# Routing and cells of the dense expert blocks built during the prompt's rows; gathered rows moved beside the dense products

## Chip, cores and metric

One core of one Trainium2 chip. The metric is device microseconds of one launch, the median of the runs; the profile is of one more execution.

## The reference, cut to what matters

One trunk layer over 640 tokens of width 1024: a prompt block of 128 and four blocks of 128 latent tokens. After a mixer, the channel mixer is a product-key expert layer (PEER) with 16384 experts, 8 heads and 16 experts a head:

```
q = (hf @ w_q).reshape(T, 8, 2, 128)
s = einsum('thpd,hpkd->thpk', q, sub_keys)
v1, i1 = top_k(s[:, :, 0], 16);  v2, i2 = top_k(s[:, :, 1], 16)
cand = v1[..., :, None] + v2[..., None, :]            # 256 pairs a head
top_s, pos = top_k(cand, 16);  idx = i1 * 128 + i2 at pos
gates = softmax(top_s)
out[t] = sum_k gates[t, k] * gelu(x[t] . u_tab[idx[t, k]]) * v_tab[idx[t, k]]
```

Each token so uses 128 of the experts. The layer's output is scaled, added to the residual and normalised.

## The kernel before

All data are float32. Engines are programmed by hand, with semaphores: SyncE (SP) issues plain DMAs, GpSimd (POOL) the gathers, ScalarE (ACT) copies out of PSUM and applies functions, VectorE (DVE) does top-16, dots and sums, TensorE (PE) the products. Each engine works through its own list in order.

The five token blocks get their experts in three ways. The prompt's block and latent blocks 0 and 1 (`NG = 2`, the *gathered* blocks) fetch rows: for expert k of all 128 tokens one indirect DMA brings 128 rows of `peer_u` (4 KB each) into one slot, DVE takes 128 dot products, ACT a GELU, and a second gather brings the rows of `peer_v`. For latent blocks 2 and 3 (`ND = 2`, the *dense* blocks) all 16384 experts are computed: 64 pairs of 128-expert tiles (`NPAIR`), each with a product with U, a GELU, a product with the tokens' gates per expert, and a product with V.

The layer runs in three stages.

1. *The prompt's loop* (DVE L1446, PE L1884, ACT L906, POOL L677 on): 16 steps of 8 experts of the prompt. In a step DVE takes eight dots (`prompt_dots`, L1426), multiplies GELU and gate (L1467) and adds the last finished group of rows from PSUM (`prompt_sum`, L1437). ACT makes a diagonal matrix from each weight (L914), with which PE adds the 128x1024 V rows (`prompt_row`, L1872). Beside that the four latent blocks are routed: PE makes one query product (L1892) and one block of scores (L1899) a step, ACT copies them out, and DVE works on one head of four blocks in two steps: `best_eight` and `next_eight` over the halves (L1330 to L1344), the sums of pairs (`all_pairs`, L1357), top-16 over those, and two `pick` passes each of three 128x1024 instructions (L1363 to L1367).
2. *The build of the cells* (DVE L1541, PE L1922, ACT L953): first the exponential and normalisation of all gates, transposes of keys and gates of the dense blocks (L1916, L1919) and the final scaling of the prompt. Then for each of 256 dense tokens DVE makes two 128x128 hot matrices (L1546, L1547; a ring of eight pairs), PE multiplies them into a 128x128 table of gates by expert (L1927), ACT copies each group of four tokens into a stage (L959), and SP stores eight chunks of 2 MB in DRAM (`cells`). Between two groups DVE does one *row step* of the gathered blocks (`row_work`): one dot (L1499) and, 16 rows behind, one sum (L1516). There are 272 row steps (`ROWS + TOPK`); POOL's gathers (L701) have five slots each for U and V.
3. *The dense products* (DVE L1552, PE L1945, ACT L966): a pair p is `before_gelu(p + 2)` (L1939), the wait for the activation product of DVE (L1560), and the product with V (L1953). SP keeps three tiles of U and V ahead, 1 MB each, and one 1 MB load of cells per four pairs. DVE works off the other 208 row steps, some three a pair.

Of the kernel before, what the change touches and what calls it, by code (L numbers as in the profile page):

```python
# [51 lines left out]
GSPAN = 8  # L52
PSLOTS = 6
# [84 lines left out]
def build_trunk_layer(nc, io):  # L138

    ctx = ExitStack()  # L140
    with ctx:
# [128 lines left out]
        sc = [seg(DA, i * D, D, "p (b a n) -> p b a n", b=NL, a=2) for i in range(2)]  # L270

        topv = seg(TA, 4608, 128, "p (q a k) -> p q a k", q=4, a=2)
        topi = seg(TA, 4736, 128, "p (q a k) -> p q a k", q=4, a=2).bitcast(U32)
        topif = seg(TA, 4864, 128, "p (q a k) -> p q a k", q=4, a=2)
        pairv = seg(TA, 4992, 64, "p (q k) -> p q k", q=4)
        pairp = seg(TA, 5056, 64).bitcast(U32)
        posa = seg(TA, 5120, 64).bitcast(U32)
        posb = seg(TA, 5184, 64).bitcast(U32)
        posaf = seg(TA, 5248, 64)
        posbf = seg(TA, 5312, 64)  # L280
        psel = [seg(TA, 5376 + 64 * i, 64, "p (q k) -> p q k", q=4) for i in range(2)]
        key = [m.rearrange(pat) for m, pat in ((rope[:, :, :, :], "p a b c -> p (a b c)"), (mask[:, :, :], "p h n -> p (h n)"))]
        keyb = [k.rearrange("p (b h k) -> p b h k", b=NL, h=PH) for k in key]
        gsum = seg(TA, 5504, 32)
        grec = seg(TA, 5536, 32)
        cand = seg(DA, 2 * D, D, "p (q i j) -> p q i j", q=4, i=16)
        onehot = seg(RA, 5120, D)
# [8 lines left out]
        IDX = seg(RA, 13056, NG * P, "p (b h k) -> p b h k", b=NG, h=PH).bitcast(U32)  # L296
        GATE = seg(RA, 13568, 512, "p (b h k) -> p b h k", b=NL, h=PH)
# [11 lines left out]
        keyT = [seg(RA, 14080 + 256 * i, ND * P) for i in range(3)]  # L309
# [3 lines left out]
        junku = seg(TA, 5 * D, D)  # L313
        diag = [seg(DA, 4096 + i * P, P) for i in range(DSLOTS)]
# [118 lines left out]
        lat_order = [("q", 0)]  # L433
        for i in range(NQ + 1):
            lat_order += [("q", i + 1)] if i + 1 < NQ else []
            lat_order += [("s", i)] if i < NQ else []
            lat_order += [("pv", i - 1, 0), ("pv", i - 1, 1)] if i >= 1 else []
        lat_ticket = {name: T_LAT + t for t, name in enumerate(lat_order)}

        def t_q(i):  # L440
            return lat_ticket["q", i]

        def t_s(i):
            return lat_ticket["s", i]

        def t_pv(i, j):
            return lat_ticket["pv", i, j]

        T_PEER = T_LAT + len(lat_order)
# [16 lines left out]
        def readout(eng, t):  # L466
# [12 lines left out]
            psum_ready""".split()  # L479
# [70 lines left out]
        def _(sp):  # L550
# [10 lines left out]
            sp.wait_ge(s["topk_done"], PH)  # L561
            for c in range(2):
                sp.dma_start(gt2[c], io["mod_scratch"][c:c + 1, 5 * D:6 * D].to_broadcast([P, D])).then_inc(s["mod3_loaded"], 16)
            sp.dma_start(fing, io["final_g"].to_broadcast([P, D])).then_inc(s["mod3_loaded"], 16)

            def load_utile(p):
                if p >= 3:
                    sp.wait_ge(s["pre_filled"], p - 2)
                sp.dma_start(utile[p % 3], io["peer_ut"][p, :, :].rearrange("q (a k e) -> q a k e", a=2, k=KD)).then_inc(
                    utile_full[p % 3], 16)  # L570

            def load_vtile(p):
                if p >= 3:
                    sp.wait_ge(s["v_used"], p - 2)
                sp.dma_start(vtile[p % 3], io["peer_v"][p * 2 * P:(p + 1) * 2 * P, :].rearrange("(a q) d -> q a d", a=2)).then_inc(
                    vtile_full[p % 3], 16)
# [8 lines left out]
            sp.wait_ge(s["pair_ready"], PH)  # L585
            sp.wait_ge(s["pu_used"], P)
            sp.wait_ge(s["pv_used"], P)
# [12 lines left out]
            load_gtile(1)  # L600
            for p in range(NPAIR):
# [4 lines left out]
                if p + 3 < NPAIR:  # L606
                    load_vtile(p + 3)
            for n, b in enumerate((0, 1, 2, 3, 4)):
# [7 lines left out]
        def _(g):  # L616
# [53 lines left out]

            g.wait_ge(s["prompt_topk"], 1)
# [22 lines left out]
            g.wait_ge(s["pair_ready"], PH)  # L694
            g.wait_ge(s["pu_used"], P)
            for what, n in row_steps(0, ROWS + TOPK):
                rows = urow if what == "dot" else vrow
                if n >= RSLOTS:
                    g.wait_ge(s["urow_used"] if what == "dot" else s["vrow_used"], n - RSLOTS + 1)
                at = IDX[:, n // P, n % P // TOPK, n % TOPK:n % TOPK + 1]  # L700
# [1300 lines left out]
```

## Time and profile before

| | us |
|---|---|
| median of 3 runs (2382.0 to 2384.28) | 2382.33 |
| the profiled execution | 2387.16 |
| its span, first to last instruction | 2385.3 |
| DVE busy | 1565.3 |
| PE busy | 2032.9 |
| POOL busy | 937.1 |
| ACT busy | 277.4 |

Busy shares are means over stages with different limits; a stage is read from the windows and timelines. PE's clock has two levels, 1.2 and 2.4 GHz; the profile gives the granted one as a share of the upper. A share over 1.0 of the DMA engines means that packets overlap.

### The profile page before, as it was taken

The numbers are of one execution on the slowest core, as the hardware profiler recorded it, in microseconds if no ns is written. First come the engines' busy times: TensorE is split into PE (matmuls) and PEld (weight loads), VectorE is DVE, ScalarE is ACT, GpSimd is POOL, SyncE is SP. The second block draws the span as 40 slices with busy tenths as digits, with TensorE's granted clock in tenths as the row PEclk, the third lists the DMA queues.
The fourth block names the chain that finished last, engine by engine and source line by source line (L and its number), as shares of the span: only waits on it lengthen the run. The fifth ranks groups of instructions, "written<-read, shape, count | busy, mean of one in ns | idle before, by whom it ended". The sixth has DMA issues, their size and how long they took to land.

```text
span 2385.3 us, 19492 instructions
## 1 busy us (share of the span) xinstructions
PE 2032.9 (85%) x6566; PEld 1190.3 (50%) x6566; DVE 1565.3 (66%) x3418; ACT 277.4 (12%) x604; POOL 937.1 (39%) x811
## 2 busy tenths in 40 slices
PE   6999898668887998998565557999999999999996
PEld 2443654223643443443254445566666666666663
DVE  1485522674157999999899994646655555665545
ACT  2101221101112211111121110000000000000000
POOL 1000000000002767767356664545555555555531
PEclk9999998889898999999755558999999999999998
DMA  7145311002615999998688889999999999999983
GB/s 277 58 176 193 120 36 36 0 0 96 209 61 171 339 356 374 342 345 320 228 297 318 307 310 360 408 383 408 409 408 408 408 395 393 388 409 409 408 324 133
DMA packets 192754, 657.24 MB, mean 276 GB/s; under 512 B 16143, under 2 KB 32730, under 8 KB 183120
## 3 DMA queue, kind: packets, MB, share of 16 engines
q0 software_dynamic: 114672, 418.94, 46.9%
q1 hardware_dynamic: 77984, 237.06, 26.1%
q8 instruction: 53, 0.87, 0.1%
q14 instruction: 45, 0.37, 0.0%
HBM read 635.97 MB, written 19.97 MB: 275 GB/s over the span
## 4 chain that ended last, share of the span: by engine, by line
PE 37%; DVE 28%; DMA 9%; issue 2%; ACT 1%; SPq 0%; DVEq 0%; ACTq 0%; PEldq 0%
PE bank L1939 16%; PE bank L1953 15%; DMA W<-in_peer_ut 8%; PE bank L1588 4%; DVE RA L1426 4%; DVE RA L1499 3%; DVE HA L1547 3%; DVE TA L1516 2%; DVE W L1426 2%; DVE HA L1546 2%; DVE TA L1333 1%; DVE TA L1344 1%; DVE DA L1336 1%; PE bank L1844 1%; DVE TA L1341 1%
## 5 line engine op out<-in xcount | busy, mean ns | idle before, releaser
L701 POOL DMA_INDIRECT RA<-in_peer_u,RA x256 | 379.5, 1482 | 435.2 <-DVE sml L1499 380.5
L1939 PE MATMUL bank<-RA,W 128*128 128x256 f32 x2048 | 462.3, 385 | 37.6 <-DMA W<-in_peer_ut 37.5
L1939 PEld LDWEIGHTS bank<-RA,W 128*128 128x128 f32 x2048 | 394.0, 193 | 124.0 <-issue 36.6
L1953 PE MATMUL bank<-W,HA 128*128 128x512 f32 x1024 | 449.6, 592 | 0.0
L1516 DVE SCALAR_TENSOR_TENSOR TA<-RA,row_gates,TA 128x1024 f32<-128x1024 f32 x254 | 327.1, 1288 | 1.7
L1499 DVE CUSTOM_DVE_ANT_0 RA<-RA,HA 128x1024 f32<-128x1024 f32 x256 | 311.9, 1218 | 0.1
L1953 PEld LDWEIGHTS bank<-W,HA 128*128 128x128 f32 x1024 | 194.6, 190 | 218.5 <-issue 215.3
L701 POOL DMA_INDIRECT RA<-in_peer_v,RA x256 | 249.3, 974 | 118.9 <-issue 77.1
L1927 PE MATMUL bank<-HA 128*128 128x128 f32 x512 | 138.5, 452 | 116.8 <-DVE HA L1547 116.8
L1927 PEld LDWEIGHTS bank<-HA 128*128 128x128 f32 x512 | 119.7, 312 | 135.7 <-DVE HA L1547 126.9
L682 POOL DMA_INDIRECT RA<-in_peer_u,RA x86 | 103.4, 1202 | 206.6 <-DVE RA L1380 121.5
L1588 PE MATMUL bank<-W,HA 128*128 128x512 f32 x320 | 141.2, 602 | 5.3 <-ACT HA L747 5.3
L1892 PE MATMUL bank<-RA,W 128*128 128x512 f32 x240 | 124.8, 617 | 3.9 <-PE bank L1872 3.9
L659 POOL DMA_DIRECT2D TA<-in_hy_norm_g x1 | 0.6, 560 | 277.3 <-DVE HA L1267 277.3
L1560 DVE TENSOR_TENSOR HA<-DA 128x512 f32<-128x512 f32 x21 | 14.6, 694 | 140.4 <-PE bank L1953 116.3
L1588 PE MATMUL bank<-HA,W 128*128 128x128 f32 (+1 forms) x384 | 106.6, 436 | 0.0
L1426 DVE CUSTOM_DVE_ANT_0 RA<-RA,HA 128x1024 f32<-128x1024 f32 x86 | 102.1, 1223 | 2.5 <-DMA RA<-in_peer_u,RA 1.4
L1872 PE MATMUL bank<-DA 128*128 128x512 f32 x176 | 85.8, 618 | 20.7 <-ACT DA L914 10.2
L1588 PEld LDWEIGHTS bank<-W,HA 128*128 128x128 f32 x320 | 61.2, 193 | 82.9 <-issue 77.5
L1560 DVE TENSOR_TENSOR HA<-DA,TA 128x512 f32<-128x512 f32 x22 | 15.2, 693 | 132.1 <-PE bank L1953 132.1
L1588 PE MATMUL bank<-W,TA 128*128 128x512 f32 x160 | 80.3, 666 | 13.3 <-ACT TA L711 12.5
L1872 PE MATMUL bank<-W,DA 128*128 128x512 f32 x168 | 80.9, 610 | 12.0 <-DVEq L1441 5.6
(300 smaller groups left out, 2304.9 us busy)
## 6 DMA issues: line engine op xcount, KB each, us to landing
W<-in_peer_ut SPq DMA_DIRECT2D x64, 1024.0 KB, 12.3
W<-in_peer_v SPq DMA_DIRECT2D x64, 1024.0 KB, 9.0
W<-in_w_ada SPq DMA_DIRECT2D x12, 2048.0 KB, 9.3
W<-in_peer_wq SPq DMA_DIRECT2D x8, 2048.0 KB, 11.2
cells<-W SPq DMA_DIRECT2D x8, 2048.0 KB, 9.5
W<-in_w_in SPq DMA_DIRECT2D x7, 2048.0 KB, 13.0
W<-in_w_out SPq DMA_DIRECT2D x4, 2048.0 KB, 9.0
DA<-cells SPq DMA_DIRECT2D x8, 1024.0 KB, 20.4
```

What stands on the lines that cost most here:

```text
L682: g.indirect_dma_start(out=pu[n % PSLOTS], out_offset=None, in_=io["peer_u"], in_offset=bass.IndirectOffsetOnAxis(ap=IDXP[:, n // TOPK, n ...
L701: g.indirect_dma_start(out=rows[n % RSLOTS], out_offset=None, in_=io["peer_u" if what == "dot" else "peer_v"], in_offset=bass.IndirectOffs ...
L1426: V.tensor_tensor_reduce(out=pu[n % PSLOTS], in0=pu[n % PSLOTS], in1=H2[:, 0, :], scale=1.0, scalar=0.0, op0=ALU.mult, op1=ALU.add, accum_ ...
L1499: V.tensor_tensor_reduce(out=urow[n % RSLOTS], in0=urow[n % RSLOTS], in1=H2[:, 1 + n // P, :], scale=1.0, scalar=0.0, op0=ALU.mult, op1=AL ...
L1516: V.scalar_tensor_tensor(acc, v, w, acc, ALU.mult, ALU.add).then_inc(s["vrow_used"], 1)
L1547: V.tensor_scalar(hot2[i], iota[:, :], keyT[1][:, t:t + 1], keyT[2][:, t:t + 1], ALU.is_equal, ALU.mult).then_inc(s["hot_ready"], 1)
L1588: ins = MM(out, l, r, start=(i == 0), stop=(i == len(pairs) - 1))
L1872: ins = MM(ps[:, :], diag[n % DSLOTS], pv[n % PSLOTS][:, j * 512:(j + 1) * 512], start=(k == 0), stop=(k == PSTEP - 1))
L1892: ins = MM(ps[:, :], w[:, k, c], h2T[:, k, 1:NB, :], start=(k == 0), stop=(k == KD - 1))
L1927: MM(bank[4 + g % 4][:, t % 4 * P:(t % 4 + 1) * P], hot2[t % 8], hot1[t % 8], start=True, stop=True).then_inc(s["cell_filled"], 1)
L1939: ins = MM(ps[:, a * ND * P:(a + 1) * ND * P], utile[p % 3][:, a, k, :], h2T[:, k, 1 + NG:NB, :], start=(k == 0), stop=(k == KD - 1))
L1953: ins = MM(bank[2 * b + j][:, :], act_w[p % 2][:, a, b * P:(b + 1) * P], vtile[p % 3][:, a, j * 512:(j + 1) * 512], start=(p == 0 and a == ...
```

## The change

- Routing of the dense blocks alone is done in the prompt's loop: `dense_slice` works on two heads of two blocks at a time, in five slices over two steps, in steps 2 to 9. PE makes two query products and two blocks of scores a step in steps 0 to 7; ACT copies the scores of the gathered blocks into the area of the residual X, which POOL first spills to DRAM (`x1`).
- The cells are built in steps 10 to 16 of the same loop (`STEPS = 17`): some nine groups of four tokens a step, between the dots on DVE (`hot_group`) and between the rows on PE (`cell_group`) and ACT (`cells_out`).
- The routing of the gathered blocks is done beside the dense products: five slices (`row_slice`) per two heads, over pairs 0 to 2, 4 to 8, 9 to 13 and 14 to 18; exponential and normalisation follow at pairs 3, 9, 14 and 19. All 272 row steps come after that: none before pair 4, three a pair in pairs 4 to 18, then five a pair. Rows go by 16 experts of one block, then of the other.
- SP loads the first tiles of U and V before the last cells are stored. X comes back from DRAM at pair 32, and the prompt's final scaling is done at pair 50.

```diff
...
-        BUILD_ROWS = [(g, g + 1) for g in range(NPAIR)]
-        left = ROWS + TOPK - NPAIR
-        DENSE_ROWS = [(NPAIR + left * p // NPAIR, NPAIR + left * (p + 1) // NPAIR) for p in range(NPAIR)]
+        def row_place(n):
+            c = n // TOPK
+            return c % 2, c // 2 * TOPK + n % TOPK
+        def row_share(p):
+            early = 3 * (min(p, 19) - 4)
+            if p <= 4:
+                return 0
+            return early + (ROWS + TOPK - 45) * max(p - 19, 0) // (NPAIR - 19)
+        DENSE_ROWS = [(row_share(p), row_share(p + 1)) for p in range(NPAIR)]
...
+        def step_heads(s):
+            return range(2 * s, 2 * s + 2) if s < NQ // 2 else ()
+        def step_cells(s):
+            n = STEPS - CELL_STEP
+            i = s - CELL_STEP
+            return range(NPAIR * i // n, NPAIR * (i + 1) // n) if i >= 0 else ()
+        def step_slices(s):
+            j, half = (s - 2) // 2, s % 2
+            return [(j, k) for k in ((2, 3, 4) if half else (0, 1))] if 2 <= s < 10 else []
+        def pair_slices(p):
+            if p < 3:
+                return [(0, k) for k in ((0, 1), (2, 3), (4,))[p]]
+            j, k = (p + 1) // 5, (p + 1) % 5
+            return [(j, k)] if 1 <= j < 4 else []
@@ SP @@
-            load_utile(2)
-            load_vtile(2)
             for c in range(NCHUNK):
                 sp.wait_ge(s["stage_filled"], (c + 1) * (TCHUNK // 4))
                 sp.dma_start(io["cells"][c], ...)
+                if c == NCHUNK - 2:
+                    sp.wait_ge(s["pu_used"], P)
+                    load_utile(0)
+                    sp.wait_ge(s["pv_used"], P)
+                    load_vtile(0)
             sp.wait_ge(stage_stored[0], 16 * (NCHUNK // 2))
-            load_utile(0)
-            load_vtile(0)
-            sp.wait_ge(stage_stored[1], 16 * (NCHUNK // 2))
             load_utile(1)
             load_vtile(1)
+            sp.wait_ge(stage_stored[1], 16 * (NCHUNK // 2))
             load_gtile(0)
+            load_utile(2)
+            load_vtile(2)
             load_gtile(1)
...
+                if p == NPAIR // 2:
+                    sp.wait_ge(s["gates_ready"], 5)
+                    sp.dma_start(XF, io["x1"]).then_inc(s["x_back"], 16)
@@ POOL @@
+            for b in range(NB):
+                g.wait_ge(s["x1_ready"], b + 1)
+                g.dma_start(io["x1"][:, b * D:(b + 1) * D], X[:, b, :]).then_inc(s["x_spilled"], 16)
@@ ACT @@
+            act.wait_ge(s["x_spilled"], 16 * NB)
+            def queries_out(i):
+                act.wait_ge(s["q_filled"], i + 1)
+                if i >= 2:
+                    act.wait_ge(s["s_filled"], i - 1)
+                A.copy(qTl[i % 2], bank[4 + i % 2][:, :]).then_inc(s["q_read"], 1)
+            def scores_out(i):
+                j, hh, half = i // 4, i // 2 % 2, i % 2
+                if i % 4 == 0 and j >= 2:
+                    act.wait_ge(s["topk_done"], j - 1)
+                act.wait_ge(s["s_filled"], i + 1)
...
+            def cells_out(g):
...
+                act.wait_ge(s["cell_filled"], 4 * (g + 1))
...
+                A.copy(stage[c % 2][:, :, t:t + 4], bank[4 + g % 4][:, :]...).then_inc(s["stage_filled"], 1)
@@ ACT, one step of the loop @@
+                if st == CELL_STEP:
+                    expert_exp(GATED, 4)
...
+                for k in range(PSTEP):
+                    if cells and k == PSTEP // 2:
+                        prompt_gelu(st)
+                    if st >= 1:
+                        n = (st - 1) * PSTEP + k
...
+                        A.activation(diag[n % DSLOTS], ident[:, :], ACT.Copy, scale=pwgt[:, n:n + 1])...
+                    if heads and k % 4 == 1:
+                        scores_out(heads[k // 4])
+                    if heads and k % 4 == 3 and heads[k // 4] + 1 < NQ:
+                        queries_out(heads[k // 4] + 1)
+                    for g in cells[len(cells) * k // PSTEP:len(cells) * (k + 1) // PSTEP]:
+                        cells_out(g)
...
+                if not cells:
+                    prompt_gelu(st)
@@ DVE @@
+            def route(R, S, k, sel):
+                if k == 0:
+                    best_eight(*halves(R, S))
+                elif k == 1:
+                    next_eight(*halves(R, S))
+                elif k == 2:
+                    all_pairs(R)
+                    best_eight(*pairs(R))
+                elif k == 3:
+                    next_eight(*pairs(R))
+                    first_keys(R, sel)
...
+            def dense_slice(j, k):
...
+                if k == 0:
+                    dve.wait_ge(s["s_read"], 4 * j + 4)
+                if k < 4:
+                    route(route_p, S, k, keyb[0][:, :, cols])
+                else:
+                    pick(route_p, 1, keyb[1][:, :, cols])
+                    dve.sem_inc(s["topk_done"], 1)
+                    shift_gates(route_p, ..., "pair_ready")
...
+            def hot_group(g):
+                for t in range(4 * g, 4 * g + 4):
+                    i = t % 8
+                    if t >= 8:
+                        dve.wait_ge(s["cell_filled"], t - 7)
...
@@ DVE, one step of the loop @@
+                if st < NQ:
+                    prompt_dots(st, range(0, 3))
+                if st >= 2:
+                    prompt_sum(st - 2)
...
+                for j, k in slices[:1]:
+                    dense_slice(j, k)
+                for g in cells[:len(cells) // 2]:
+                    hot_group(g)
+                if st < NQ:
+                    prompt_dots(st, range(3, 6))
+                if st == 0:
+                    next_eight(*pairs(route_p))
+                    prompt_experts(1)
+                for j, k in slices[1:]:
+                    dense_slice(j, k)
+                if st < NQ:
+                    prompt_dots(st, range(6, 8))
...
+                    dve.wait_ge(s["pgelu_ready"], st + 1)
+                    V.tensor_tensor(pwgt[:, c], ...)
...
+                for g in cells[len(cells) // 2:]:
+                    hot_group(g)
@@ DVE, a dense pair, after the activation product @@
+                for j, k in pair_slices(p):
+                    row_slice(j, k)
+                if p in EXPERT_PAIR:
+                    j = EXPERT_PAIR.index(p)
+                    dve.wait_ge(s["exp_done"], 2 + j)
+                    normalize(route_g, GATEG[:, :, 32 * j:32 * j + 32]..., 2 + j)
...
                 row_work(*DENSE_ROWS[p])
@@ PE @@
+            def scores(i):
+                pe.wait_ge(s["q_read"], i + 1)
...
+            def cell_group(g):
+                if g >= 4:
+                    pe.wait_ge(s["stage_filled"], g - 3)
+                for t in range(4 * g, 4 * g + 4):
+                    pe.wait_ge(s["hot_ready"], t + 1)
+                    MM(bank[4 + g % 4]..., hot2[t % 8], hot1[t % 8], start=True, stop=True).then_inc(s["cell_filled"], 1)
@@ PE, one step of the loop @@
+                for half, i in enumerate(heads):
+                    q = i + 1
+                    for k in range(KD):
+                        if q < NQ:
...
+                            ins = MM(bank[4 + q % 2][:, :], w[:, k, q % 4 * P:(q % 4 + 1) * P], h2T[:, k, 1:NB, :], ...)
...
+                        if k == 2:
+                            scores(i)
+                        if st >= 1 and k % 2:
+                            prompt_row((st - 1) * PSTEP + 4 * half + k // 2)
...
+                if not heads:
+                    for k in range(PSTEP):
+                        prompt_row((st - 1) * PSTEP + k)
+                        for g in cells[len(cells) * k // PSTEP:len(cells) * (k + 1) // PSTEP]:
+                            cell_group(g)
...
```

## Rows read from the trace of the kernel before

**Rows 1.** Windows by stage: busy PE, PEld, DVE, ACT, POOL; clock, DMA share, GB/s

```profile
752.00:1172.00 420.00, 368.80 (x904) 164.77 (x902) 404.56 (x1231) 69.99 (x183) 283.96 (x254) 0.96 0.90 328
...
1184.00:1433.00 249.00, 138.51 (x512) 119.69 (x512) 248.76 (x696) 40.61 (x71) 145.04 (x115) 0.50 0.87 308
...
1469.00:2364.00 895.00, 871.73 (x2979) 569.20 (x2977) 509.71 (x656) 40.90 (x75) 468.55 (x385) 0.99 0.98 386
```

**Rows 2.** DMA rate: the page's 40 slices, and one window of the dense products

```profile
GB/s 277 58 176 193 120 36 36 0 0 96 209 61 171 339 356 374 342 345 320 228 297 318 307 310 360 408 383 408 409 408 408 408 395 393 388 409 409 408 324 133
...
1710.00:1740.00 30.00, 29.10 (x104) 19.29 (x103) 19.30 (x26) 1.41 (x3) 18.09 (x15) 1.00 1.03 409
```

**Rows 3.** Chain that ended last, dense products: start, us, engine, line

```profile
1469.47 6.87 PE bank L1953 x16
...
1476.34 6.91 PE bank L1939 x32
```

**Rows 4.** DVE timeline of the prompt's loop: start us, us, instruction

```profile
757.24 1.40 DVE L1330 MAX8 TA<-DA 128x8 f32<-128x256 f32 x4
...
775.84 0.17 DVE L1467 TENSOR_TENSOR TA<-TA,RA 128x8 f32<-128x8 f32 x1 [0.28 <-ACT TA L926]
...
780.08 1.23 DVE L1426 CUSTOM_DVE_ANT_0 RA<-RA,HA 128x1024 f32<-128x1024 f32 x1
...
783.52 1.65 DVE L1330 MAX8 TA<-DA 128x8 f32<-128x128 f32 x8
...
796.98 1.23 DVE L1426 CUSTOM_DVE_ANT_0 RA<-RA,HA 128x1024 f32<-128x1024 f32 x1
...
1151.10 1.28 DVE L1437 TENSOR_TENSOR TA<-TA,bank 128x512 f32<-128x512 f32 x2
```

**Rows 5.** PE timeline of the prompt's loop

```profile
803.11 1.05 PE L1899 MATMUL bank<-RA,TA 128*128 128x128 f32 x8
...
804.00 1.88 PE L1872 MATMUL bank<-TA,DA 128*128 128x512 f32 x4
...
805.72 1.02 PE L1892 MATMUL bank<-RA,W 128*128 128x512 f32 x2
...
875.66 2.55 PE L1872 MATMUL bank<-TA,DA 128*128 128x512 f32 x4 [3.43 <-DVEq L1441]
```

**Rows 6.** Handover from ACT to PE in the prompt's loop

```profile
775.71 0.57 ACT L711 COPY TA<-bank 128x512 f32<-128x512 f32 x1
...
776.17 0.99 ACT L914 ACTIVATE DA<-ident,TA 128x128 f32<-128x128 f32 x3
...
776.63 2.57 PE L1872 MATMUL bank<-DA 128*128 128x512 f32 x4 [4.06 <-ACT DA L914]
```

**Rows 7.** ACT timeline between the prompt's loop and the build

```profile
1172.13 0.63 ACT L931 ACTIVATE RA<-RA 128x512 f32<-128x512 f32 x1 [9.07 <-DVE RA L1382]
...
1177.25 0.39 ACT L940 COPY RA<-bank 128x256 f32<-128x256 f32 x1
```

**Rows 8.** Timeline of the build of the cells, DVE and PE

```profile
1396.34 0.28 DVE L1546 TENSOR_SCALAR HA<-iota,RA 128x128 f32<-128x128 f32 x1
...
1396.93 2.16 PE L1927 MATMUL bank<-HA 128*128 128x128 f32 x8 [2.00 <-DVE HA L1547]
...
1398.16 1.21 DVE L1499 CUSTOM_DVE_ANT_0 RA<-RA,HA 128x1024 f32<-128x1024 f32 x1
```

**Rows 9.** Last copy of cells, and first activation product

```profile
1432.48 0.58 ACT L959 COPY W<-bank 128x512 f32<-128x512 f32 x1 [3.58 <-PE bank L1927]
...
1457.98 0.69 DVE L1560 TENSOR_TENSOR HA<-DA 128x512 f32<-128x512 f32 x1 [24.05 <-DMA DA<-cells]
```

**Rows 10.** Chain that ended last, the end

```profile
2364.14 2.50 DVE TA L1572 x4
```

**Rows 11.** Window in the prompt's loop, columns as in rows 1

```profile
1105.00:1152.00 47.00, 34.48 (x88) 15.56 (x87) 45.56 (x144) 7.32 (x21) 32.42 (x27) 0.94 0.93 332
```

**Rows 12.** Costliest groups on the page: DVE's sum of a row

```profile
L1516 DVE SCALAR_TENSOR_TENSOR TA<-RA,row_gates,TA 128x1024 f32<-128x1024 f32 x254 | 327.1, 1288 | 1.7
```

More of the change, by code:

```diff
@@ new lines, in cells_out, with expert_exp @@
+            def cells_out(g):
+                c = g // (TCHUNK // 4)
+                act.wait_ge(s["cell_filled"], 4 * (g + 1))
+                if c >= 2 and g % (TCHUNK // 4) == 0:
+                    act.wait_ge(stage_stored[c % 2], 16 * (c // 2))
+                t = g % (TCHUNK // 4) * 4
+                A.copy(stage[c % 2][:, :, t:t + 4], bank[4 + g % 4][:, :].rearrange("p (t i) -> p i t", t=4)).then_inc(
+                    s["stage_filled"], 1)
+            def expert_exp(gates, n):
+                act.wait_ge(s["pair_ready"], n)
+                A.activation(gates, gates, ACT.Exp).then_inc(s["exp_done"], 1)
@@ L1355, in all_pairs, with halves @@
-            def all_pairs():
-                V.tensor_copy(topif, topi)
-                link(V.tensor_tensor(cand, topv[:, :, 0, :].unsqueeze(3).to_broadcast([P, 4, 16, 16]),
-                                     topv[:, :, 1, :].unsqueeze(2).to_broadcast([P, 4, 16, 16]), ALU.add))
-            def pick(half, pos, sel):
-                oh = onehot.rearrange("p (q j) -> p q j", j=TOPK)
+            def halves(R, S):
+                return ([S[:, q, a, :] for q in range(4) for a in range(2)], [R["topv"][:, q, a, :] for q in range(4) for a in range(2)],
+                        [R["topi"][:, q, a, :] for q in range(4) for a in range(2)])
@@ new lines, in pairs, with all_pairs @@
+            def pairs(R):
+                pp = R["pairp"].rearrange("p (q k) -> p q k", q=4)
+                return ([cand[:, q, :, :].rearrange("p i j -> p (i j)") for q in range(4)],
+                        [R["pairv"][:, q, :] for q in range(4)], [pp[:, q, :] for q in range(4)])
+            def all_pairs(R):
+                V.tensor_copy(R["topif"], R["topi"])
+                link(V.tensor_tensor(cand, R["topv"][:, :, 0, :].unsqueeze(3).to_broadcast([P, 4, 16, 16]),
+                                     R["topv"][:, :, 1, :].unsqueeze(2).to_broadcast([P, 4, 16, 16]), ALU.add))
@@ new lines, in shift_gates, with experts @@
+            def shift_gates(R, gate, shifted):
+                q = gate.shape[1]
+                V.tensor_tensor(gate, R["pairv"].rearrange("p (b h) k -> p b h k", b=q),
+                                R["pairv"][:, :, 0:1].to_broadcast([P, 4, TOPK]).rearrange("p (b h) k -> p b h k", b=q),
+                                ALU.subtract).then_inc(s[shifted], 1)
+            def experts(R, sel, idx, done):
+                pick(R, 1, sel[1])
+                V.scalar_tensor_tensor(idx, sel[0], float(NKEYS), sel[1], ALU.mult, ALU.add).then_inc(s[done], 1)
@@ L1873, in prompt_row @@
                              start=(k == 0), stop=(k == PSTEP - 1))
-                    if k == PSTEP - 1 and j == 0:
-                        done(ins, t)
                 ins.then_inc(s["pv_used"], 1)
-                if k == PSTEP - 1:
-                    pe.wait_ge(s["pv_used"], n + 1)
-                    pe.sem_inc(bank_filled[t_pv(i, 1) % 8], 1)
-            w = weight(pe, W_Q)
-            product(free_bank(pe, t_q(0))[:, :], t_q(0), [(w[:, k, 0:P], h2T[:, k, 1:NB, :]) for k in range(KD)])
@@ L1920, in _ @@
-            ins.then_inc(s["key_filled"], 1)
-            pe.wait_ge(s["key_ready"], 2)
-            for t in range(ND * P):
-                g = t // 4
-                pe.wait_ge(s["hot_ready"], t + 1)
-                if g >= 4 and t % 4 == 0:
-                    pe.wait_ge(s["stage_filled"], g - 3)
-                MM(bank[4 + g % 4][:, t % 4 * P:(t % 4 + 1) * P], hot2[t % 8], hot1[t % 8], start=True, stop=True).then_inc(
-                    s["cell_filled"], 1)
+            w = weight(pe, W_Q)
```

420 lines of the change are left out of this document (192 added, 228 removed).

## The prediction

> **What bounds the kernel now.** I read the windows by stage first, then the timelines of VectorE (DVE) and TensorE (PE) inside the stages that the change touches, last the DMA rates of the dense products. Three stages matter. In the prompt's loop (752 to 1172 us) DVE is busy 405 of 420 us and sets the pace, 25 us a step; PE is busy 369 us, little less. In the build of the cells (1184 to 1433) DVE is full again, and PE works at clock 0.50, its 1.2 GHz level. In the dense products (1469 to 2364) PE is busy 872 of 895 us, and the DMA engines have a share of 0.98 [rows 1]: two resources bind there together, and this decides the case. The chip moves about 408 GB/s when it is full: the page's slices stand at 408 to 410, and a window with a share of 1.03 moved 409 [rows 2]. A pair of expert rows needs 6.87 + 6.91 = 13.78 us of PE [rows 3]; over 64 pairs 882 of the 895 us.
>
> **The work before the dense products.** A step's prices on DVE [rows 4]: three dots in 783.52 - 780.08 = 3.44 us, so 1.15 each and 9.2 a step; from 757.24 to 780.08, without five dots and 0.4 us for GELU and product, 16.7 us for the pair top-16, both picks and the experts; from 783.52 to 796.98, without three dots, 10.0 us for the top-16 of the halves; a pass of 128x1024 1.2 us, with its cast about 1.4, for the sums of pairs; the prompt's sum 1.28 and 0.2 of wait. The change keeps one set of this size for every two steps (two heads of two dense blocks instead of one head of four blocks), so even steps of 2 to 9 cost DVE 10.0 + 9.2 + 2.0 = 21.2 us, odd ones 16.7 + 1.4 + 9.2 + 2.0 = 29.3 us.
>
> PE [rows 5]: a prompt row starts 1.72 us after the one before (804.00 to 805.72), a query product is eight calls of half of that, 6.9 us, a block of scores 0.89. All 16 query products now go into steps 0 to 7, two a step: 8 x 1.72 + 2 x 6.9 + 2 x 0.89 = 29.3 us where a step had 21.5. So PE binds steps 1 to 6, and DVE's odd steps are level with it. Step 0's weight product comes 4.2 us later, at 780.1 (the second pick, 775.84 to 780.08, moves ahead of it); 0.8 us on (775.84 to 776.63) PE has its first row [rows 4, 6]. Step 1 ends at 780.9 + 27.6 = 808.5, step 6 at 808.5 + 5 x 29.4 = 955.5. In step 7 PE has one query product less and DVE's 29.3 binds: 985. Steps 8 and 9 are DVE's: 985 + 21.2 + 29.3 = 1035.5. Then exponential, normalisation, transposes and copies, 5.5 us as today (1172.13 to 1177.64) [rows 7]: 1041.
>
> Steps 10 to 16 build the cells. DVE makes four hot pairs in 1398.16 - 1396.34 = 1.82 us [rows 8]; 9.1 groups a step, 16.6, with dots and sum 27.8 us. On PE a group of cells is eight instructions of the form of the scores: 0.89 us at 2.4 GHz, against 2.16 in today's build [rows 5, 8]. But ScalarE (ACT) now handles in one order the diagonal of row k, the copy of group k, and the diagonal of row k+1. So PE waits after each group for a copy (775.71 to 776.17) and a diagonal (776.17 to 776.63) [rows 6], 0.9 to 1.0 us. Row and group cost 1.72 + 0.89 + 1.0 = 3.6 us; eight of them, a ninth group and some 1.3 us for the product in mid-step make 31 us, PE busy 22 of them. The loop now ran at clock 0.96, so I add 4 us in all. Seven steps: 217 + 4, end at 1262 instead of 1433.1 (1432.48 + 0.58) [rows 9]. That takes **171 us** off. From below: DVE alone needs 27.8 a step, 22 us less in all. From above: at 1.2 GHz 8 x (3.44 + 2.16 + 1.0) + 2.2 = 55 us a step, 168 more.
>
> **Costs at nothing.** The five spills of the residual go through POOL before h2 of the last block is ready, when only two gathers stand behind them, and ACT's new wait for them lies beside the last transposes; uncovered, some 3 us (query copies and scores would come later, which step 1 needs). ACT's exponentials in pairs 3 to 19 stand behind a GELU for which PE is two pairs ahead. SP's wait for the last gates, in front of the tiles from pair 36 on, is met since pair 19. The two waits for the prompt's last rows delay only the last cells' store behind them, which is due after those rows anyway. The final scaling of the prompt (today between loop and build) moves to pair 50, where DVE has room; the reload of 2.6 MB and 1.6 MB of gates is in the bytes below.
>
> **Start of the dense products.** Today the first activation product comes 24.9 us after the last cells, since cells are stored and read back, and PE's first product with V, at 1469.47, 36.4 us after, because PE gets its first tile late [rows 3, 9]. With tile 0 loaded ahead and the first cells' load put before tile 2, I take 27: **9 us** off; between 0 and 12.
>
> **The dense products.** Nothing of the gathered rows is done beforehand any more. Today the build carried 64 row steps, 112 gathers of 128 x 4 KB = 0.524 MB: 59 MB, at 408 GB/s 144 us of DMA that must now fit beside the products. And their routing has to come first: no row before pair 4, three a pair to pair 18, then 227 steps in 45 pairs, five a pair.
> - Pairs 0 to 18: a pair moves 2.10 MB of tiles, 0.26 of cells and at most six gathers, 5.5 MB or 13.5 us, just under PE's 13.78. DVE has a slice of routing (28.1 us a set, five pairs), three row steps (a dot 1.15, a sum 1.29 [rows 4, 12]) and 0.7 for the activation product: 13.6. So 19 x 13.78 = 262, and 5 us for three engines that are level: 267.
> - Pairs 19 to 60: 211 dots and 216 sums less ten gathers already under way, 417 x 0.524 = 218.6 MB; 42 tile pairs, 88.1; ten loads of cells, 10.5; reload and gates, 4.2. That is 321.4 MB, **788 us** at 408 GB/s, 18.8 a pair. PE (13.78) and DVE (5 x 2.4 + 0.7) both wait.
> - Pairs 61 to 63 have only sums and no tile left: three products with V and one with U, 28 us. Then the end as today, 2385.3 - 2364.1 = 21.2 us [rows 10].
>
> Together 267 + 788 + 28 = 1083 us from the first V product, where 895 stand now: **188 us** more.
>
> **Sum.** -171 - 9 + 188 = +8. The new span is 1262 + 27 + 1083 + 21 = 2393 us against 2385.3. The profiled execution took 2387.16, 4.8 us above the median of 2382.33, so the median should be **2390**, 0.3% slower. A measurement of this kernel can tell about 0.2% from no change. The forecast is a small difference of two large terms.
>
> **The DMA's ceiling.** The row shows 409 GB/s at a share of 1.03 [rows 2]. The Trainium skill, "DMA: Bandwidth & Descriptors", section "Where 436 GB/s comes from", gives a fabric ceiling of 435 GB/s and an HBM limit of about 358 per core. By the first pairs 19 to 60 would take 739 us and the time 2341; by the second 898 us and 2500. This case's windows stand above the lower and never stay near the upper.
>
> **Rivals.**
> 1. *The cells cost PE nothing and DVE alone sets steps 10 to 16* (the ring of eight hot pairs and ACT's order don't hold PE up): 22 us less, 2368, faster by 0.6%. For it: PE has 8 us to spare in a step. Against it: the ACT order is fixed in the program. It decides from 1.9 us a step on (13 us in all).
> 2. *The clock falls to 1.2 GHz in steps 10 to 16*, because of the gaps: +168, 2558; for a third of the time 2446. For it: the build today, PE busy 139 of 249 us, stayed at 0.50 [rows 1]. Against it: from 1105 to 1152 PE, also with gaps, was busy 34.5 of 47 us and kept 0.94 [rows 11]; the new steps are at 22 of 31, much like that. The Trainium skill, "TensorE: Matmul & The Clock Gate", section on the HAM clock gate, has the throttled state as the default which only activity lifts; by that rule these gaps are the danger.
> 3. *Handing over costs more*: the old steps show PE waiting 3.4 us for DVE's freed banks at a step's head [rows 5]; the same in 13 new steps is +44, 2434.
> 4. *The DMA has room*: 413 GB/s would make it no change, 425 would give 2358. Against it: the slices end at 410 [rows 2].
> 5. *The change doesn't shift load*, since the rows hide in the dense stage and it stays at 895: 2390 - 188 = 2202. Against it: a DMA share of 0.98 there already [rows 1].
>
> **Chances.** The forecast, with its own range from 2378 to 2412, 0.50 (0.04 of it faster, 0.11 within 0.2%, 0.35 slower). Rival 1 0.20, rival 2 0.12, rival 3 0.11, rival 4 0.04, rival 5 0.03. Faster by more than 0.2%: 0.04 + 0.20 + 0.04 + 0.03 = 0.31; same 0.11; slower 0.35 + 0.12 + 0.11 = 0.58. The range from 2360 to 2448 takes in rivals 1 and 3 and the mild form of 2; it leaves out the two unlikely gains and the full fall of the clock.
>
> **What the profile after would show.** Right: no window with a clock of 0.5 before the dense products; the last stored cells near 1262; steps 1 to 6 with PE without gaps, 29 us each; from about 1560 on a DMA share of 1.0 at 405 to 412 GB/s in every window, pairs 18 to 19 us apart, PE waiting for DVE, and DVE for gathers. Wrong: dense pairs at 14 us after pair 19; steps 10 to 16 at 28 us or above 35; PE idle before the first V product for over 30 us. What would upset it most is the length of steps 10 to 16, which no row shows as a whole.

## The result, and the profile after

The changed kernel takes 2400.41 us (median of 4 runs, 2396.04 to 2402.69) where the kernel before takes 2382.56 (4 runs, 2382.0 to 2384.28): ratio 1.0071, 95% interval 1.0056 to 1.0086. It is 0.7% slower. The profiled execution took 2399.23 us, its span is 2396.7, 11.4 us longer than before.

The small difference is made of two large ones, as a table of the places that the prediction named shows (us from the span's start):

| | predicted | measured |
|---|---|---|
| product of GELU and gate, step 0 | 780.1 | 779.05 |
| the same, step 6 | 955.5 | 954.06 |
| step 7 | 985 | 983.05 |
| step 9 | 1035.5 | 1033.65 |
| last cells copied (before: 1433.1) | 1262 | 1265.84 |
| from there to the first product with V (before: 36.4) | 27 | 25.9 |
| pairs 0 to 18, from that product | 267 | 278.6 |
| pairs 19 to 63 | 816 | 801 |
| from the last product with V to the end (before: 21.2) | 21 | 25.5 |
| span | 2393 | 2396.7 |

So the work ahead of the dense products lost 167 us (1433.1 - 1265.84), their start 10.5, and the dense products gained 185 (279 + 801 against 895), the end 4: -167 - 10.5 + 185 + 4 = 11.5.

Windows of the kernel after, by stage; columns as in [rows 1] (busy PE, PEld, DVE, ACT, POOL; clock, DMA share, GB/s):

```profile
780.00:955.00 175.00, 174.03 (x477) 82.80 (x477) 127.43 (x398) 33.24 (x93) 110.05 (x98) 1.00 0.89 315
1042.00:1266.00 224.00, 167.65 (x734) 103.86 (x733) 179.96 (x619) 55.97 (x126) 94.72 (x91) 1.00 0.81 288
1292.00:1400.00 108.00, 108.00 (x376) 71.08 (x375) 73.01 (x227) 10.35 (x14) 26.62 (x24) 1.00 0.71 263
1400.00:1558.00 158.00, 146.82 (x494) 96.58 (x493) 139.84 (x321) 12.64 (x20) 85.53 (x69) 0.97 0.97 374
1700.00:1850.00 150.00, 115.11 (x356) 71.04 (x356) 95.58 (x119) 4.17 (x9) 77.60 (x73) 0.87 1.03 409
...
1570.00:2364.00 794.00, 650.14 (x2051) 407.25 (x2049) 550.76 (x686) 29.77 (x60) 458.01 (x414) 0.91 1.02 404
```

Steps 1 to 6 of the prompt's loop fill PE (174 of 175 us). Steps 10 to 16, which build the cells, fill neither PE (168 of 224) nor DVE (180), at full clock. The first dense pairs fill PE and leave the DMA engines at 263 GB/s. From pair 19 on (1570) the DMA engines are full and PE is not: 650 of 794 us, where it had 872 of 895 before [rows 1]. The page's 40 slices show the same step:

```profile
PEclk9999998888998999989999999999988888999988
...
GB/s 294 63 162 183 120 36 36 0 0 130 209 52 193 342 314 279 315 273 344 339 232 238 288 369 385 354 408 408 408 409 411 408 405 409 409 384 404 408 411 224
```

No slice of the clock falls to the 0.50 that the build had before (a shorter stretch does, from 1028 to 1042, told below at rival 2); 12 of the 13 slices before the last carry 404 to 411 GB/s, the figure at which the slices of before saturate [rows 2].

What was waited for from 1558 to 2340: engine, tile and line, releaser; us in total, times, longest:

```profile
POOL RA L731 <- DVE TA L1632: 130.4, 89, 4.7
...
DVE TA L1632 <- DMA RA<-in_peer_v,RA: 114.6, 99, 4.3
DVE RA L1615 <- DMA RA<-in_peer_u,RA: 110.1, 100, 3.1
PE bank L2077 <- DVE HA L1661: 105.6, 24, 8.9
...
PE bank L2063 <- DMA W<-in_peer_ut: 34.5, 9, 13.8
```

PE waits for DVE's activation product, and a third as long for tiles of U; DVE waits for gathered rows of both tables, and POOL, which issues the gathers, for the slots that DVE frees. What they wait for in the end are transfers, at 404 GB/s on the mean; the kernels with half the bytes show it below. PE's timeline in steps 10 to 16 (rows of the prompt are L1986, groups of cells L2006):

```profile
1108.25 1.05 PE L2006 MATMUL bank<-HA 128*128 128x128 f32 x8
1110.28 1.98 PE L1986 MATMUL bank<-W,DA 128*128 128x512 f32 x4 [0.97 <-ACT DA L993]
1112.10 1.05 PE L2006 MATMUL bank<-HA 128*128 128x128 f32 x8
1114.13 1.98 PE L1986 MATMUL bank<-DA 128*128 128x512 f32 x4 [0.97 <-ACT DA L993]
```

and ACT's beside it:

```profile
1109.34 0.59 ACT L958 COPY W<-bank 128x512 f32<-128x512 f32 x1 [2.96 <-PE bank L2006]
1109.83 0.40 ACT L993 ACTIVATE DA<-ident,TA 128x128 f32<-128x128 f32 x1
```

One row and one group repeat every 3.85 us (1108.25 to 1112.10), of which PE stands 0.97 for a diagonal that ACT makes only after it has copied the group out.

### The profile page after: what moved, and what is told of

It reads as the page before. It is cut to its first block, busy times and chain, and to the rows that moved or that the text cites. A ratio compares the mean times of both kernels' runs of the same rounds, so it can differ in the third digit from the quotient of the medians.

```text
span 2396.7 us, 19469 instructions
## 1 busy us (share of the span) xinstructions
PE 2003.8 (84%) x6566; PEld 1144.6 (48%) x6566; DVE 1590.7 (66%) x3426; ACT 285.2 (12%) x633; POOL 886.0 (37%) x816
## 4 chain that ended last, share of the span: by engine, by line
PE 31%; DMA 25%; POOL 7%; DVE 5%; issue 4%; ACT 3%; DVEq 0%; SPq 0%; POOLq 0%; ACTq 0%
DMA RA<-in_peer_v,RA 17%; PE bank L1986 8%; POOL RA L731 7%; DMA RA<-in_peer_u,RA 6%; PE bank L2063 5%; PE bank L2077 5%; PE bank L1702 4%; PE bank L2036 4%; DMA W<-in_peer_ut 3%; PE bank L2006 2%; PE bank L1958 1%; ACT W L958 1%; DVE TA L1632 1%; ACT DA L993 1%; PE bank L1996 1%
## 5 line engine op out<-in xcount | busy, mean ns | idle before, releaser
L2077 PE MATMUL bank<-W,HA 128*128 128x512 f32 x1024 | 490.2, 635 | 109.3 <-DVE HA L1661 109.2
L2063 PE MATMUL bank<-RA,W 128*128 128x256 f32 x2048 | 470.3, 389 | 49.6 <-DMA W<-in_peer_ut 48.9
L2063 PEld LDWEIGHTS bank<-RA,W 128*128 128x128 f32 x2048 | 399.2, 196 | 139.1 <-DMA W<-in_peer_ut 63.4
L731 POOL DMA_INDIRECT RA<-in_peer_u,RA x256 | 302.8, 1183 | 355.5 <-DVE sml L1615 238.9
L2077 PEld LDWEIGHTS bank<-W,HA 128*128 128x128 f32 x1024 | 206.3, 204 | 360.7 <-issue 237.8
L731 POOL DMA_INDIRECT RA<-in_peer_v,RA x256 | 275.9, 1078 | 192.9 <-DVE TA L1632 137.2
L1702 PE MATMUL bank<-W,HA 128*128 128x512 f32 x320 | 140.7, 600 | 5.3 <-ACT HA L777 5.3
L712 POOL DMA_INDIRECT RA<-in_peer_u,RA x86 | 98.2, 1141 | 56.0 <-DVE TA L1519 30.3
L2036 PE MATMUL bank<-RA,W 128*128 128x512 f32 x240 | 114.0, 592 | 0.0
L1519 DVE CUSTOM_DVE_ANT_0 RA<-RA,HA 128x1024 f32<-128x1024 f32 x86 | 102.1, 1220 | 12.9 <-DMA RA<-in_peer_u,RA 12.3
L1986 PE MATMUL bank<-TA,DA 128*128 128x512 f32 x168 | 83.8, 623 | 25.6 <-ACT DA L993 24.1
L1986 PE MATMUL bank<-DA 128*128 128x512 f32 x176 | 86.5, 616 | 21.9 <-ACT DA L993 20.3
L1986 PE MATMUL bank<-W,DA 128*128 128x512 f32 x168 | 80.9, 605 | 25.1 <-ACT DA L993 23.6
L1702 PEld LDWEIGHTS bank<-W,HA 128*128 128x128 f32 x320 | 61.0, 192 | 82.5 <-issue 77.2
L1566 DVE TENSOR_SCALAR HA<-iota,TA 128x128 f32<-128x128 f32 x256 | 72.7, 284 | 29.4 <-PE bank L2006 29.4
L1567 DVE TENSOR_SCALAR HA<-iota,TA 128x128 f32<-128x128 f32 x256 | 89.2, 349 | 0.0
L1702 PEld LDWEIGHTS bank<-HA,W 128*128 128x128 f32 x384 | 59.3, 192 | 46.5 <-issue 46.5
## 6 DMA issues: line engine op xcount, KB each, us to landing
W<-in_peer_ut SPq DMA_DIRECT2D x64, 1024.0 KB, 12.9
```

The costliest lines, as they stand in the source:

```text
L712: g.indirect_dma_start(out=pu[n % PSLOTS], out_offset=None, in_=io["peer_u"], in_offset=bass.IndirectOffsetOnAxis(ap=IDXP[:, n // TOPK, n ...
L731: g.indirect_dma_start(out=rows[n % RSLOTS], out_offset=None, in_=io["peer_u" if what == "dot" else "peer_v"], in_offset=bass.IndirectOffs ...
L1519: V.tensor_tensor_reduce(out=pu[n % PSLOTS], in0=pu[n % PSLOTS], in1=H2[:, 0, :], scale=1.0, scalar=0.0, op0=ALU.mult, op1=ALU.add, accum_ ...
L1566: V.tensor_scalar(hot1[i], iota[:, :], keyT[0][:, t:t + 1], None, ALU.is_equal)
L1567: V.tensor_scalar(hot2[i], iota[:, :], keyT[1][:, t:t + 1], keyT[2][:, t:t + 1], ALU.is_equal, ALU.mult).then_inc(s["hot_ready"], 1)
L1702: ins = MM(out, l, r, start=(i == 0), stop=(i == len(pairs) - 1))
```

## The experiments

Two questions were put: what made the dense products longer by 185 us (the gathers' bytes, or a change of order), and what the order on ACT costs in steps 10 to 16. The kernel before ran at 2384.91 us beside the first four kernels and at 2382.95 beside the last three; the ratios are to that.

**ACT's order alone.** In steps 10 to 16 the diagonal of row k + 1 is made ahead of the copies of group k, so that PE's next row needs no copy first:

```diff
...
                 for k in range(PSTEP):
...
-                        A.activation(diag[n % DSLOTS], ident[:, :], ACT.Copy, scale=pwgt[:, n:n + 1])...
+                            diagonal((st - 1) * PSTEP + k + 1)
...
                     for g in cells[len(cells) * k // PSTEP:len(cells) * (k + 1) // PSTEP]:
                         cells_out(g)
```

> Only the order on ScalarE changes in steps 10 to 16: the diagonal of row k+1 is made before the copy of the cells of group k. Theory (the ScalarE order makes TensorE wait about 1 us after each group): these steps fall from 31.8 us to VectorE's 27.8 to 28.5, the last cells are copied near 1241 instead of 1265.8, and the time falls by 20 to 25 us, to about 2377, since the dense products that follow are bound by bytes and take as long as before. Rival (the ring of eight hot pairs or the clock sets the step): steps stay at 31 to 32 us and the time at 2400.

Measured: 2367.59 us, ratio 0.9924 [0.9908, 0.9939], span 2366.9, 33 us under the change as it was. PE's timeline:

```profile
1104.77 1.05 PE L2015 MATMUL bank<-HA 128*128 128x128 f32 x8
1105.66 1.88 PE L1995 MATMUL bank<-DA 128*128 128x512 f32 x4
1107.38 1.05 PE L2015 MATMUL bank<-HA 128*128 128x128 f32 x8
...
1115.07 1.75 PE L2015 MATMUL bank<-HA 128*128 128x128 f32 x8 [2.30 <-DVE HA L1576]
```

The gap of 0.97 is gone and row plus group repeat every 2.61 us (1104.77 to 1107.38); now PE waits for DVE's hot pairs instead, about twice a step (18.6 us in ten waits from 1057 to 1197). The products of steps 11 to 15 come 27.4 to 28.9 us apart, which is DVE's pace, instead of 31.8. The last cells are copied at 1231.3 instead of 1265.8, and the time from the first to the last activation product is 1085.6 us against 1081.4: the dense stage hardly changes. The gain was expected at 20 to 25 us. From the product of step 9 to the last copy it is 37 us (232.2 to 195.5), and 14 of them come from step 16, whose product to last copy shrinks from 48.9 to 34.5 us, because DVE has no dots left there, and without ACT's order PE waits for hot pairs only once. That step had been counted like the others.

**Half the gathered bytes, in both kernels.** The gathers of latent blocks 0 and 1 bring 512 of a row's 1024 columns (half rows, into alternating halves of the slot). This leaves out half of each gathered row; and as the index now counts half rows, the rows come from the first half of the table. All instructions of DVE, PE and POOL keep their number.

```diff
-g.indirect_dma_start(out=rows[n % RSLOTS], ..., in_=table, ...)
+g.indirect_dma_start(out=rows[n % RSLOTS][:, n // RSLOTS % 2 * 512:n // RSLOTS % 2 * 512 + 512], ...,
+                     in_=table.rearrange("n (a d) -> (n a) d", a=2), ...)
```

After the change:

> Leaves out half of the bytes of every gathered row of latent blocks 0 and 1: each gather brings 512 of the 1024 columns (from the first rows of the table seen as half rows), and everything else, the dots, sums and gathers by number, stays. Theory (DMA bytes bind pairs 19 to 63): demand there falls to 212 MB, 520 us at 408 GB/s, below TensorE's 579 us for 42 pairs, so pairs go to 13.8 us, the dense products take about 900 us instead of 1083, and the time is about 2215. Rival (VectorE's row work, its waits or GpSimd's issues set the pairs): pairs stay near 18 us and the time near 2400.

Measured: 2221.61 us (two runs, 2215.61 and 2227.61; the trace is of the longer), ratio 0.9314 [0.929, 0.9338]. Before the change:

> The same half gathers in the kernel before, nothing else. Theory: there the dense products are at TensorE's bound already (882 of 895 us), so they lose only their waits for tiles, some 10 us; the build is set by VectorE and doesn't move: about 2370. So without the bytes the change would gain some 155 us. Rival (the kernel before is bound by DMA in its dense products throughout): falls by more than 40 us.

Measured: 2351.09 us, ratio 0.9857 [0.984, 0.9874]. The window of its dense products, columns as above:

```profile
1466.00:2320.00 854.00, 854.00 (x2965) 562.85 (x2963) 507.79 (x655) 40.89 (x75) 471.53 (x385) 1.00 0.81 285
```

With full bytes the change costs 18 us, with half of them it gains 129 (2351.09 - 2221.61). From its first to its last activation product the dense stage takes 906.5 us with half bytes after the change and 859.2 before it: of the 189 us between the two kernels (1081.4 - 892.4) 47 are left. Only the bytes differ, so the other 142 hang on the gathers' transfer time: what the order of rows or the routing among the pairs costs of them, it costs through the DMA engines. The expectation for the kernel before was too small, though: -34 us where -12 was expected. Those 859.2 us were 892.4 with whole rows, and PE, which had seemed only 23 us short of full, is busy without a gap. So the old dense products had already lost 33 us to the DMA engines.

With half bytes the changed kernel is not bound by PE alone. Windows of late pairs:

```profile
1800.00:1900.00 100.00, 100.00 (x348) 65.61 (x347) 82.25 (x106) 4.28 (x9) 79.27 (x69) 1.00 0.95 347
1900.00:2000.00 100.00, 96.11 (x331) 63.00 (x330) 86.80 (x112) 4.85 (x9) 80.00 (x66) 0.98 0.93 341
```

and POOL's timeline in the second of them:

```profile
1909.45 0.95 POOL L731 DMA_INDIRECT RA<-in_peer_u,RA  x1 [0.30 <-issue]
1910.70 0.95 POOL L731 DMA_INDIRECT RA<-in_peer_v,RA  x1 [0.30 <-issue]
1911.95 1.96 POOL L731 DMA_INDIRECT RA<-in_peer_u,RA  x1 [0.30 <-issue]
```

POOL is busy 80 us with 66 gathers and spends 0.30 us between two of them: 80 + 66 x 0.3 = 99.8 of 100 us. It issues without a pause, 1.5 us a gather, so ten gathers a pair need 15 us where PE needs 13.8. If the transfers were cheaper, the next bound in the late pairs would be the issuing on GpSimd, which the prediction had not looked at; it fits the 47 us. They lie wholly in pairs 19 to 63, where the activation products span 654.2 us after the change and 606.0 before it; up to pair 19 the two kernels take 252.3 and 253.2. From 1540 to 2190 POOL is busy 518 us with 426 gathers, and 518 + 426 x 0.3 = 646 of 650 us. No run makes the issue cheaper, so this stays a reading of the trace.

**Rows spread evenly.** The 272 row steps are laid evenly over pairs 4 to 63, four or five a pair, instead of three up to pair 18 and five after it.

```diff
-            early = 3 * (min(p, 19) - 4)
-            if p <= 4:
-                return 0
-            return early + (ROWS + TOPK - 45) * max(p - 19, 0) // (NPAIR - 19)
+            return (ROWS + TOPK) * max(p - 4, 0) // (NPAIR - 4)
```

> The changed kernel with its 272 row steps spread evenly over pairs 4 to 63 (4.5 a pair) instead of three a pair to pair 18 and five after. Theory (total bytes at a full DMA set the end; what counts is the time in which the DMA engines are not full): pairs 4 to 9 are used better, about 15 to 25 us less, 2375 to 2385. Rival 1 (the pace of late pairs is set by something else than bytes, so that only the number of rows in them counts): 227 - 204 = 23 row steps fewer at 3.6 us, but the early pairs become that much longer: no change. Rival 2 (VectorE, with routing slices and rows, binds the early pairs at 17 us or more): 10 to 20 us more.

Measured: 2382.66 us, ratio 0.999 [0.9981, 0.9998]; from the first to the last activation product 1063.6 us instead of 1081.4. The even spread alone brings back as much as the change lost, by using the DMA engines earlier: they move 407 GB/s from 1398 to 1500, where the change as it was moved 374 from 1400 to 1558.

**The rows moved, nothing else.** In the kernel before, the build does no row steps, and all 272 go evenly over the 64 pairs. The routing, the cells and their place stay as they were.

```diff
-        BUILD_ROWS = [(g, g + 1) for g in range(NPAIR)]
-        left = ROWS + TOPK - NPAIR
-        DENSE_ROWS = [(NPAIR + left * p // NPAIR, NPAIR + left * (p + 1) // NPAIR) for p in range(NPAIR)]
+        BUILD_ROWS = [(0, 0) for g in range(NPAIR)]
+        left = ROWS + TOPK
+        DENSE_ROWS = [(left * p // NPAIR, left * (p + 1) // NPAIR) for p in range(NPAIR)]
```

> The kernel before with one part of the change alone: no row step in the build of the cells, all 272 spread over the 64 dense pairs. Theory (rows that leave the build cost their DMA time in the dense products): the build falls from 249 us to VectorE's 64 x 1.82 = 117, or to 138 if the clock stays at 1.2 GHz, 110 to 133 us less; the dense products get 112 gathers, 59 MB or 144 us more, of which some 30 us fit into what is idle today: 105 to 120 more; time 2365 to 2395. Rival (rows hide beside the dense products): falls by the whole 110 to 133 us, to about 2260.

Measured: 2376.44 us, ratio 0.9972 [0.9963, 0.9982]. Its build and its dense products:

```profile
1184.00:1302.00 118.00, 113.45 (x502) 77.76 (x502) 117.90 (x511) 37.74 (x64) 0.00 (x0) 0.95 0.36 152
1500.00:2200.00 700.00, 612.94 (x2045) 398.22 (x2045) 463.74 (x582) 25.80 (x53) 384.64 (x352) 0.95 1.03 408
```

The cells are done at 1305.0 instead of 1433.1, 128 us earlier, and the dense products (first to last activation product) take 1016.5 us instead of 892.4, 124 more. This one edit of an order reproduces three quarters of the change's gain and two thirds of its loss, and they nearly cancel here too. The two come about differently: in the build the rows cost DVE's time (busy 249 of 249 us, the DMA engines at 308 GB/s [rows 1], and 118 of 118 without them), in the dense products they cost transfer time (408 GB/s). That both prices are about 125 us is a matter of these sizes, and so luck. Of the other 65 us of the change's loss (189.0 - 124), 18 go with the even spread of the edit before; the remaining 47 (routing beside the pairs, no rows before pair 4, the reload of X) no run separates.

**Order and spread together**, that is, the first and the fourth edit in one kernel:

> The changed kernel with the first edit and the even rows from pair 4 on. Theory (front and dense products add up, since the one moves the start and the other the bytes per pair): 2400 - 33 - 18, about 2350. Rival (what is won ahead is lost again to the DMA engines): stays near 2367, as with the first edit alone.

Measured: 2347.09 us, ratio 0.9853 [0.9838, 0.9868]. 2400.4 - 33 - 18 = 2349.4 was the sum of the two; they add.

**And the rows started early.** On top of that, routing slices 0 to 2 of the first two heads of the gathered blocks run before pair 0, while DVE would wait for the cells to come back from DRAM; slices 3 and 4 run in pair 0, the gates are normalised at pair 1, and rows go evenly over pairs 2 to 63.

```diff
-EXPERT_PAIR = (3, 9, 14, 19)
+EXPERT_PAIR = (1, 9, 14, 19)
...
-            if p < 3:
-                return [(0, k) for k in ((0, 1), (2, 3), (4,))[p]]
+            if p < 1:
+                return [(0, 3), (0, 4)]
...
-            return (ROWS + TOPK) * max(p - 4, 0) // (NPAIR - 4)
+            return (ROWS + TOPK) * max(p - 2, 0) // (NPAIR - 2)
...
+            dve.wait_ge(s["cell_filled"], ND * P)
+            for k in range(3):
+                row_slice(0, k)
```

> The changed kernel with three edits: ScalarE's diagonal ahead of the copy in steps 10 to 16; the first routing set of the gathered blocks (slices 0 to 2) ahead of pair 0, where VectorE waits for cells, slices 3 and 4 in pair 0, its softmax in pair 1; the 272 row steps spread evenly over pairs 2 to 63. Theory (the DMA engines' idle time before the rows begin is what is left to gain): 33 us from the first edit as measured, 18 from even rows as measured, some 8 to 12 from two pairs more with rows: about 2340. Rival (VectorE's early pairs become the bound): no better than the first two edits, 2350.

Measured: 2333.58 us, ratio 0.9788 [0.9774, 0.9801], the fastest here and 2.1% under the kernel before. Its windows:

```profile
1260.00:1360.00 100.00, 92.91 (x311) 60.20 (x310) 74.06 (x183) 5.83 (x10) 52.65 (x43) 0.97 0.88 337
1360.00:1460.00 100.00, 92.35 (x320) 61.81 (x319) 92.18 (x199) 9.33 (x14) 58.21 (x50) 0.97 1.03 407
1560.00:2200.00 640.00, 544.39 (x1787) 347.58 (x1786) 429.90 (x537) 24.55 (x49) 355.00 (x323) 0.94 1.03 408
```

The DMA engines move 337 GB/s in the first hundred us and 407 from 1360 on, where the change as it was moved 263 and 374 in its first two windows. First to last activation product: 1047.4 us, 34 less than after the change.

## Why the prediction was right, and where it was not

**Steps 0 to 9** came within 2 us. PE binds steps 1 to 6 at 29.2 us on the mean (29.4 predicted; single steps take 27.5 to 32.2), DVE the three after; the prices read from [rows 4, 5] held because the operations are the same ones in a new order.

**Steps 10 to 16.** The end missed by 4 us (1265.8 for 1262). The mechanism is the one foretold: 0.97 us after each group, for 0.9 to 1.0 predicted, from copy and diagonal [rows 6]. Row and group took 3.85 us, not 3.6, a step 31.8, not 31 and a share of the clock; step 10 was shorter, step 16 much longer (48.9 from its product to the last copy). The four us added for a clock of 0.96 were not needed for it: it stood at 1.00. Rival 1, that ACT's order costs PE nothing, did not come, but its price was put at 22 us, and with the order turned round 34 us came off the cells' end. The step that failed there is that all seven steps were priced alike; that the end came within 4 us is partly luck, since a short step 10 (24.4 us from product to product) pays for part of the long step 16.

**The clock (rival 2)** stayed up from 1044 on, with PE busy 168 of 224 us and a gap of about one us after each group, where the old build had 0.50 with PE busy 139 of 249 [rows 1]. But the sign "no window with a clock of 0.5 before the dense products" fails for a short stretch: ahead of the transposes for step 10 PE waits 12.9 us for DVE (to 1036.6), and from 1028 to 1042 the clock is 0.50. The first row after it takes 3.75 us instead of 1.98; from 1044 on the clock is 1.00 again. By the rule of the Trainium skill, "TensorE: Matmul & The Clock Gate", section on the HAM clock gate, that the throttled state is the default and activity lifts it, the trace agrees: the clock fell while PE had nothing to do and rose with the first rows and groups, and the gaps of one us did not bring it down.

**Rival 3** (3.4 us at the head of each step) does not show: from 1042 to 1266 PE waits 55.6 us for ACT's diagonals, in 55 waits, and 0.7 us for anything else.

**The start of the dense products** took 25.9 us for 27.

**Pairs 0 to 18** failed in size: 278.6 us, not 267. The five us for "three engines that are level" should have been 17. PE's timeline shows where they went; PE waits for U tiles, since the DMA engines are full by then (412 GB/s from 1534 to 1557):

```profile
1472.18 7.03 PE L2077 MATMUL bank<-W,HA 128*128 128x512 f32 x16
1484.02 8.86 PE L2063 MATMUL bank<-RA,W 128*128 128x256 f32 x32 [4.81 <-DMA W<-in_peer_ut]
...
1534.31 7.03 PE L2077 MATMUL bank<-W,HA 128*128 128x512 f32 x16
1546.58 10.09 PE L2063 MATMUL bank<-RA,W 128*128 128x256 f32 x32 [5.24 <-DMA W<-in_peer_ut]
```

Two 1 MB tiles came late, for pairs 16 and 20: 13.5 us of transfer in 13.78 of PE leaves no room for transfers that bunch, and they do (311 GB/s from 1500 to 1534, 412 right after). Both tiles were issued by SP after a 1 MB load of cells (1452.96 and 1514.47), and came 18.1 and 18.8 us after their issue (1465.88, 1527.74), where the median is 12.9. The prediction had spread that load as 0.26 MB on every pair, while it comes once in four. No run separates this load from the gathers.

**Pairs 19 to 63** failed in size the other way: 801 us, not 788 + 28. Pairs 61 to 63 took 25 of them (from 2346.20 to 2371.15) for 28, with the last eleven gathers beside them. Pairs 19 to 60 took 775.9 (1570.28 to 2346.20), 18.5 a pair for 18.8. The rate was right, 406 GB/s for 408; the bytes were not: 406 x 775.9 is 315 MB, where 321.4 were counted. The term that was mis-sized is the "ten gathers already under way". The POOL column of the pairs before shows 97 gathers:

```profile
1292.00:1570.00 278.00, 266.82 (x911) 175.79 (x910) 219.52 (x555) 23.00 (x34) 117.58 (x97) 0.98 0.87 332
```

The 45 dots and 29 sums of these pairs need 74, so 23 were done or under way, not ten, since DVE is ahead of PE's products with V (its activation product of pair 20 comes at 1563.67). The 13 more are 6.8 MB.

**The end** cost 4 us more than "as today". DVE had six sums of rows left behind its last activation product, waiting for their gathers:

```profile
2363.28 0.68 DVE L1661 TENSOR_TENSOR HA<-DA,TA 128x512 f32<-128x512 f32 x1
...
2367.82 5.48 DVE L1632 SCALAR_TENSOR_TENSOR TA<-RA,row_gates,TA 128x1024 f32<-128x1024 f32 x4 [0.94 <-DMA RA<-in_peer_v,RA]
2373.33 2.36 DVE L1681 TENSOR_TENSOR TA<-TA,DA 128x1024 f32<-128x1024 f32 x2
```

They end at 2373.30, two us after PE's last product (2371.15), and the multiplications of L1681 (the two gathered blocks by their scale) follow them; in the kernel before they stood beside that product, from 2356.47 on.

**The DMA's ceiling (rival 4)** held: 408 GB/s as the working figure gave the time of the bytes that were moved within 1%, and the mean from 1570 on, 404, left no room. (The slices of before end at 409, not 410 [rows 2].) The 409 GB/s at share 1.03 lie between the 435 and 358 of the Trainium skill, "DMA: Bandwidth & Descriptors", section "Where 436 GB/s comes from"; the measured figure decides. **Rival 5** fell with the two kernels of half bytes: the change does shift load, and the load is bytes.

**From the span to the median.** The span was forecast within 3.7 us, but by luck in part: the stages missed by +3.8, -1.1, +11.6, -15 and +4.5 us, and these cancel. The median missed by 10.4. The other 6.7 come from the step "4.8 us above the median, so the median should be 2390". That offset was no property of the program: after the change the profiled execution lies 1.2 us below the median (2399.23 against 2400.41), and the span is 2.5 us under its own execution's time. The four runs of the changed kernel alone spread over 6.65 us, and one execution's place in that scatter was carried over to another kernel. The span plus 1.86, the old execution's own surplus (2387.16 - 2385.3), would have given 2395.

Two more readings of the trace were too mild: the old dense products had lost 33 us to the DMA engines, not the 13 that 882 of 895 us of products suggested; and the uneven spread of rows cost 18 us, which the split into pairs 0 to 18 and 19 to 60 had shown without its being named as a loss.

## What to carry to other kernels

When work moves from one stage to another, add up the bytes of each stage and not only the busy times: 59 MB moved out of a stage with a slow engine cost about as much (124 us for 128) in a stage whose DMA engines were full, whichever engine waited. Before moving such work, look for stretches where the full resource idles (here the first dense pairs at 263 GB/s) and start the transfers there. Where one engine serves two chains in one order, make first what the other engine needs next: two lines exchanged on ACT were worth 33 us.

## What the runs showed of the hardware

- The build of the cells ran at a granted clock of 0.50 with row steps between the groups (PE busy 139 of 249 us), and at 0.95 without them (113 of 118 us): the slow clock came with PE waiting for DVE and went with it.
- In the DMA-bound pairs the clock falls to 0.87 (1700 to 1850), with PE waiting some 35 of 150 us. Products after a wait then take up to 10.1 us instead of 7.0; but DVE waits for PE only 6.6 us from 1558 to 2340, so little hangs on it.
- A gather of 128 rows occupies POOL for 0.95 to 1.96 us, and 0.30 lies between two; halving its bytes did not make that less (from 1800 to 2000 us 1.2 us on the mean with half bytes, 1.1 with whole ones). What decides between 0.95 and 1.96 is not shown by these runs.
